# Splitting the first down slab of an expert's chunk ahead of the copy of its turned columns

## The diff under test

The loops over the chunks on ScalarE (`hi_to`) and on VectorE (`lo_to`) get one more call each, in steps whose own chunk is small. In such a step the two calls ahead of `turned_hidden` find only slabs of the small chunk, which are not split; the new call takes in the slab behind them, `slab_of(c, 2) + 2`, which is the first down slab of chunk c-1. Until now that slab was split by the first call of the loop behind `turned_hidden`.

```diff
--- before.py
+++ after.py
@@ -1974,6 +1974,8 @@
                         width = 512 if j < 5 else 256
                         for s in range(2):
                             hi_to(min(slab_of(c, s) + 2, main_end - 1))
+                        if j >= 5:
+                            hi_to(min(slab_of(c, 2) + 2, main_end - 1))
                         if c > 0:
                             turned_hidden(c - 1)
                         for s in range(2, 4):
@@ -2897,6 +2899,8 @@
                         width = 512 if j < 5 else 256
                         for s in range(2):
                             lo_to(min(slab_of(c, s) + 2, main_end - 1))
+                        if j >= 5:
+                            lo_to(min(slab_of(c, 2) + 2, main_end - 1))
                         if c > 0:
                             turned_hidden(c - 1)
                         for s in range(2, 4):
```

## The program it belongs to

```python
N_EXPERTS = 8
TOP_K = 2
D_FF_EXPERT = 3584

def swiglu(h, wg, wu, wd):
    return (jax.nn.silu(h @ wg) * (h @ wu)) @ wd

def moe_swiglu(h, router, wg, wu, wd):
    B, S, D = h.shape
    t = h.reshape(B * S, D)
    logits = t.astype(jnp.float32) @ router.astype(jnp.float32)
    top_v, top_i = lax.top_k(logits, TOP_K)
    top_w = jax.nn.softmax(top_v, axis=-1)
    gates = jnp.sum(jax.nn.one_hot(top_i, N_EXPERTS, dtype=jnp.float32)
                    * top_w[..., None], axis=1)
    out = jnp.zeros_like(t)
    for e in range(N_EXPERTS):
        out = out + gates[:, e:e + 1].astype(t.dtype) * swiglu(t, wg[e], wu[e], wd[e])
    return out.reshape(B, S, D)
```

## The kernel as it stood

| what | value |
|---|---|
| median of three runs | 1807.03 us |
| the profiled execution | 1805.34 us, span 1803.5 us |
| PE busy (matmul) | 1734.2 us, 96% of the span |
| DVE busy | 1183.6 us, 66% |
| ACT busy | 913.9 us, 51% |
| moved by DMA | 495.13 MB, mean 275 GB/s |
| granted TensorE clock | 0.998 |
| splitL (DVE, L2159), one of 128x2048 | 2272 ns from `raw`, 2288 ns from `rawx` |
| splitH (ACT, L1461), one of 128x2048 | 1889 ns from `raw`, 1913 ns from `rawx` |

### Its profile

One profiled execution on the slowest core, in us unless ns is written; L12 is line 12 of the kernel. 1 busy time (PEld: TensorE's weight loads), 2 busy tenths in 40 slices (PEclk: granted clock), 3 DMA queues, 4 the chain that ended last, 5 costly groups with the idle time before them and its releaser, 6 DMA issues.

```text
span 1803.5 us, 25131 instructions
## 1 busy us (share of the span) xinstructions
PE 1734.2 (96%) x10391; PEld 1421.9 (79%) x10391; DVE 1183.6 (66%) x1517; ACT 913.9 (51%) x992; POOL 55.9 (3%) x71
## 2 busy tenths in 40 slices
PE   7999998999999999999999999999999999999997
PEld 7988887899897999998777777776776777676774
DVE  6664576866788665579677665665665665765653
ACT  5445655554464444344556553555455555454542
POOL 0000000000060000050000000000000000000000
PEclk9999999999999999999999999999999999999999
DMA  9433443565544465645659999999999999999995
GB/s 322 157 94 122 151 148 113 176 233 187 170 158 140 138 219 176 209 125 203 233 210 360 370 402 383 418 412 400 364 386 383 404 385 409 410 386 400 404 410 210
DMA packets 157545, 495.13 MB, mean 275 GB/s; under 512 B 9609, under 2 KB 99439, under 8 KB 114415
## 3 DMA queue, kind: packets, MB, share of 16 engines
q1 hardware_dynamic: 152911, 489.04, 71.6%
q10 hardware_dynamic: 4512, 4.40, 0.9%
HBM read 492.36 MB, written 1.05 MB: 274 GB/s over the span
## 4 chain that ended last, share of the span: by engine, by line
PE 81%; DVE 11%; ACT 6%; issue 2%; DMA 0%; ACTq 0%; DVEq 0%
PE bank L567 22%; PE bank L569 21%; PE bank L568 21%; DVE splitL L2159 6%; PE bank L1233 4%; PE bank L1266 4%; ACT splitH L1461 4%; PE bank L1212 1%; DVE co L2615 1%; PE bank L1168 1%; PE bank L1027 1%; PE bank L596 1%; PE bank L710 1%; PE bank L733 1%; PE bank L1085 0%
## 5 line engine op out<-in xcount | busy, mean ns | idle before, releaser
L2159 DVE TENSOR_TENSOR splitL<-raw,splitH 128x2048 fp32r<-128x2048 f32 (+1 forms) x248 | 561.5, 2272 | 155.3 <-ACT splitH L1461 154.5
L1461 ACT ACTIVATE splitH<-raw 128x2048 fp32r<-128x2048 f32 (+2 forms) x250 | 469.5, 1889 | 118.5 <-PE bank L569 106.8
L567 PE MATMUL bank<-RAH,splitH 128*128 128x256 f32 x1088 | 311.7, 286 | 7.1 <-DVE RAL L2169 3.3
L569 PE MATMUL bank<-RAH,splitL 128*128 128x256 f32 x1088 | 307.7, 283 | 0.0
L568 PE MATMUL bank<-RAL,splitH 128*128 128x256 f32 x1088 | 307.7, 283 | 0.0
L567 PE MATMUL bank<-splitH,RBH 128*128 128x512 f32 x736 | 293.4, 399 | 3.3 <-DVE splitL L2159 3.3
L569 PE MATMUL bank<-splitH,RBL 128*128 128x512 f32 x736 | 287.5, 391 | 0.0
L568 PE MATMUL bank<-splitL,RBH 128*128 128x512 f32 x736 | 286.9, 390 | 0.0
L2159 DVE TENSOR_TENSOR splitL<-rawx,splitH 128x2048 fp32r<-128x2048 f32 x89 | 203.1, 2288 | 28.6 <-ACT splitH L1461 28.1
L567 PEld LDWEIGHTS bank<-RAH,splitH 128*128 128x128 f32 x1088 | 208.4, 192 | 11.8 <-DVE RAL L2169 4.5
L568 PEld LDWEIGHTS bank<-RAL,splitH 128*128 128x128 f32 x1088 | 208.5, 192 | 1.0
(11 more groups left out here) (340 smaller groups left out, 2217.7 us busy)
## 6 DMA issues: line engine op xcount, KB each, us to landing
raw<-in_moe_wg SPq DMA_DIRECT2D x71, 1024.0 KB, 7.5
raw<-in_moe_wd SPq DMA_DIRECT2D x69, 1024.0 KB, 8.7
raw<-in_moe_wu SPq DMA_DIRECT2D x68, 1024.0 KB, 9.0
rawx<-in_moe_wu SPq DMA_DIRECT2D x44, 1024.0 KB, 8.5
rawx<-in_moe_wd SPq DMA_DIRECT2D x43, 1024.0 KB, 9.0
rawx<-in_moe_wg SPq DMA_DIRECT2D x41, 1024.0 KB, 9.4
raw<-in_w_in SPq DMA_DIRECT2D x24, 1024.0 KB, 6.5
raw<-in_w_up SPq DMA_DIRECT2D x22, 1024.0 KB, 5.1
```

The lines of the kernel that those rows point to most:

```text
L567: e.matmul(o, lh, rh, start=start, stop=False)
L569: return e.matmul(o, ll, rh, start=False, stop=stop)
L1461: return e.activation(o, src, ACT.Copy)
L2159: e.tensor_tensor(l[:, 0:size], raws[home[n]][:, 0:size], h[:, 0:size].bitcast(F), ALU.subtract)\
```

## Timing with the edit

New time over old: 0.9864, so faster.

| | before | after |
|---|---|---|
| median | 1806.78 us (1804.96 to 1807.79, 4 runs) | 1781.52 us (1781.01 to 1782.06, 4 runs) |
| ratio | | 0.9864, 95% interval 0.9852 to 0.9876 |
| span of the profiled execution | 1803.5 us | 1780.2 us |
| PE busy | 1734.2 us, 96% | 1736.2 us, 98% |
| ScalarE's waits for a down slab to land, 940 to 1760 us | none | 69.4 us in 15 waits |

The kernel is 25.3 us faster (1806.78 - 1781.52); in the profiled executions the span is 23.3 us shorter. TensorE does the same 10391 matmuls in nearly the same busy time (2.0 us more), so the gain is idle time of TensorE that is gone.

What follows compares the result with a forecast made beforehand. TensorE was taken to bound the kernel where the change acts. 20 steps x 1.2 us is 24 us, less 2 us for other waits leaves 22 us: predicted 1785 us, range 1779 to 1796.

Steps and rivals of the forecast that it cites:

- Where the kernel was bound: Between 960 and 1780 us TensorE bounds; 21 waits for split slabs' low parts, 23.5 us, nearly all in 20 steps.
- What the change moves: First down slab's split moves into ScalarE's 9.98 us idle stretch; turned columns' copy not held up, second low part until 1226.3.
- The landing of the slab: In the step shown, load issued from 1204.02, 10.0 us median to landing, there near 1214, split over by about 1219.
- The sum: Over the 20 steps, 1.2 us each gives 24 us; less 2 us leaves a gain of 22 us.
- The 2 us taken off: Deduction from the 24 us for those of the 20 steps that meet another wait.
- The transfers: Near their limit but not at it: 1.5 us slices reach 426 to 442 GB/s; buffers also come free earlier.
- The 1.3%: Rise over the present mean transfer rate that the gain asks for, some 1.3%.
- The way to the other side: Late first slab holds ScalarE ahead of turned columns, perhaps 0.4 us in each of 20 steps: 1815 us; chance of slower 0.03.

## Afterwards

### Why the prediction was right

**Where the kernel was bound.** The prediction said that nearly all of TensorE's 21 waits for split slabs in the experts belong to 20 steps in which a small chunk has a big chunk's down pass behind it, and that no transfer bounds the stage. Right, and this is the main cause of the measured outcome: in those 20 steps TensorE stood idle for 1.21 us until VectorE had made the low part of the first down slab, because ScalarE made its high part only after copying the turned columns, for which it had waited idle. With the change TensorE's waits in the experts fell from 27.0 us in 24 to 2.5 us in 3, and the time from 1806.78 to 1781.52 us. With the change made in only ten of the twenty steps, ten waits were left and 13.8 us were gained.

**What the change moves.** The prediction put the first slab's split into ScalarE's idle time of 9.98 us and expected the copy of the turned columns to be held up nowhere. Right: in the step looked at the split ended 2.49 us before the turned columns came, in the tightest step 1.19 us. The second slab's low part was over when the prediction said, near 1226.3 on the clock of the kernel before. That ScalarE's order carries the gain was shown by the kernel in which ScalarE alone was changed: 1782.74 us, though VectorE then made its low part, as before, behind that of the turned columns. The other half alone, VectorE's order without ScalarE's, made it worse: 1833.07 us.

**The landing of the slab.** Here a step missed in size. The prediction took 10.0 us from issue to landing and had the slab there near 1214 and its split done by 1219. In the same step of the changed kernel the issue of the pair of down loads began at 1198.71 and ScalarE was released by the landing at 1211.87, 13.2 us later; on the clock of the kernel before, in which this step lies 5.31 us later, that is near 1217.2, some 3 us later than said, with the high part over near 1219.1 and the low part near 1221.4. The same load took 11.0 us in the kernel before, so 1 us of the miss lay in taking the median of the stretch for this load. The other 2.1 us came with the change, as the transfers of 1160 to 1260 us went from 407 to 421 GB/s; that the loads wait longer behind each other at that rate is likely, but no run tested it. It cost nothing: in the tightest step 1.19 us were left ahead of the turned columns, and over 2 us of slack behind them.

**The sum.** 20 x 1.2 us = 24 us was right. The 2 us taken off for steps that would meet another wait were not. No new wait appeared behind the changed steps: three waits are left, 2.5 us in all. The forecast gain was 22 us and the measured one 25.3 us, with a time of 1781.52 us against 1785, inside the range. The span of the profiled executions fell by 23.3 us, within 1.2 us of the 24.5 us of waits that went. The other 2 us between span and medians lie in which executions were profiled: they took 1805.34 and 1782.06 us, one under and one over its median.

**The transfers.** The prediction said that they are near their limit but not at it, that the gain asks for some 1.3% more than their mean, and that buffers would come free earlier. They did give more: over 1160 to 1260 us the rate rose from 407 to 421 GB/s, with a share of 1.01. The 1.3% was too small: it fits the gain spread over the whole kernel, but the gain falls in the experts alone, where from 960 to 1740 us the rate rose from 394 to 407 GB/s, by 3.3%. Buffers did come free earlier, but this is no second source of the gain: TensorE waited for no landing between 900 and 1800 us, before or after. The Trainium skill, "DMA: Bandwidth & Descriptors", section "Where 436 GB/s comes from", puts the ceiling at the memory ports at 435 GB/s and says that for loads from HBM a lower one of about 358 GB/s binds; the mean of the changed kernel over 1200 to 1260 us, 421 GB/s, is below the first (single slices of 1.5 us reach 437) and clearly above the second, and the measurement decides.

**The way to the other side.** The prediction named a slab that lands late and holds ScalarE ahead of the turned columns, for 1815 us. With both down slabs split ahead of them this did happen in 4 of 20 steps, and the kernel took 1780.16 us all the same: TensorE needs the turned columns' low part only 3.5 us behind the copy and had it 1.3 us behind it, so over 2 us of lateness are covered. The way named had left out this slack. The true way to the other side was another one, a wait that grows: with VectorE's order changed alone TensorE idled 1.90 us instead of 1.21 us per step, the granted clock fell to 0.50 behind nine of the 20 waits, and the kernel took 1833.07 us.

### What to carry to other kernels

An engine with a fixed order of work that waits for a late input, with ready work queued behind that wait, delays whoever needs the ready work: look for an idle stretch ahead of a small copy, followed at once by a long operation whose result ends another engine's wait, and swap the two. Check first that the moved work's own input is there in time, and count the slack behind the late input, not only the time until it comes. Where two engines hand the work on, reorder the first one at least: reordering only the second can turn the gain into a loss.

### What the runs showed of the hardware

- A wait of TensorE can cost more than its length. With VectorE's order changed alone, 20 waits of about 1.90 us took the place of waits of 1.21 us. Behind nine of them the granted clock fell to 0.50, and the 128x512 matmuls started 0.43 us apart instead of 0.23 us; from 940 us on PE busy grew by 15.2 us, more than the 13.4 us of added waiting. None of the 20 waits of 1.21 us in the kernel before was followed by such a fall. Why nine of the twenty and not all stays open: in one step with the same 1.90 us (the down pass that began at 1235.51) the clock stayed at 1.00. The Trainium skill, "TensorE: Matmul & The Clock Gate", section "What's actually happening", says that the clock has two states, 1.2 and 2.4 GHz; the row with 0.50 agrees.
- The transfers kept 421 GB/s over 60 us with no slice of 1.5 us under 399 GB/s, from loads of 1 MB in one queue; in the step looked at a landing released ScalarE 13.2 us after the issue, against 11.0 us from issue to landing in the kernel before. In neither kernel did TensorE wait for a landing between 900 and 1800 us.
